# Router of a mixture-of-experts step: the last tile's expert rows on GpSimd, its logits earlier, and one-hot slot rows in two wide operations

### What does this kernel compute?

```python
def _hier_moe(h, w_group, w_expert, w_gate, w_up, w_down):
    t = h.reshape(B * L, D)
    p_group = softmax(t @ w_group)
    g_sel, p_g = argmax(p_group), max(p_group)
    e_logits = (t @ w_expert).reshape(-1, N_GROUPS, EXP_PER_GROUP)
    e_in = einsum('tg,tge->te', one_hot(g_sel, N_GROUPS), e_logits)
    top_v, top_i = lax.top_k(e_in, TOP_K)
    w_top = softmax(top_v) * p_g
    ...
    hid = silu(einsum('td,edf->tef', t, w_gate)) * einsum('td,edf->tef', t, w_up)
    out = einsum('tef,efd->td', hid * combine[:, :, None], w_down)

xs = _layer_norm(ALPHA * xs + m_lat[2] * ys, ln_g[l, 0], ln_b[l, 0])
moe_in = _modulate(xs, m_lat[3], m_lat[4])     # x * (1 + scale) + shift
```

### What does the change do?

The two operations that make tile 4's expert rows go from VectorE to GpSimd, where they stand in front of that tile's store. VectorE then takes the logits of tile 4 right behind those of tile 3. The ten narrow operations that made a one-hot row times its payload become two wide ones without the payload, one for each choice, and one more operation multiplies the payload into the pair rows. TensorE's ten products wait for the two wide operations.

```diff
@@ GpSimd
+                def last_expert_rows():
+                    pool.wait_ge(ln_normed, 10 * l + 5)
+                    pool.wait_ge(d_hst[0], 16 * (3 * l + 2))
+                    pool.wait_ge(h_ready, 5 * l + 4)
+                    chain(nc.gpsimd.tensor_tensor(HB[:, 0, :], X[:, 4, :], R4[:, 1, :], ALU.mult))
+                    nc.gpsimd.tensor_tensor(HB[:, 0, :], HB[:, 0, :], R3[:, 1, :], ALU.add).then_inc(h_ready, 1)
+
                 for t in range(NT):
+                    if t == 4:
+                        last_expert_rows()
                     pool.wait_ge(h_ready, 5 * l + t + 1)
                     pool.dma_start(HD[t * 128:(t + 1) * 128, :], HB[:, t % 2, :]).then_inc(d_hst[t % 2], 16)
@@ VectorE
                     chain(V.tensor_tensor(HB[:, b, :], X[:, t, :], R4[:, g, :], ALU.mult))
-                    if t < 4:
-                        shifted_rows(t)
-
-                def shifted_rows(t):
-                    b, g = t % 2, (0 if t < 4 else 1)
                     V.tensor_tensor(HB[:, b, :], HB[:, b, :], R3[:, g, :], ALU.add).then_inc(h_ready, 1)
@@
                 logits(3)
-                expert_rows(4)
                 logits(4)
                 choose(3, 2)
@@
                 V.tensor_tensor(ex, m2, m1, ALU.subtract).then_inc(rt_exp_in, 1)
-                shifted_rows(4)
                 V.memset(NXB[:, 0:1], 0.0)
@@
-                for i in range(2 * NT):
-                    V.tensor_scalar(HOT[:, i, :], const("iota_h"), INPAIR[:, i:i + 1], PAY10[:, i:i + 1], ALU.is_equal,
-                                    ALU.mult).then_inc(rt_hot, 1)
+                chain(V.tensor_tensor(PAIR, PAIR, PAY10.unsqueeze(2).to_broadcast([128, 2 * NT, NCOL]), ALU.mult))
+                for k in range(2):
+                    V.tensor_tensor(HOT[:, NT * k:NT * k + NT, :], const("iota_h").unsqueeze(1).to_broadcast([128, NT, 128]),
+                                    INPAIR[:, NT * k:NT * k + NT].unsqueeze(2).to_broadcast([128, NT, 128]), ALU.is_equal).then_inc(rt_hot, 1)
@@ TensorE
                 for i in range(2 * NT):
-                    pe.wait_ge(rt_hot, 2 * NT * l + i + 1)
+                    pe.wait_ge(rt_hot, 2 * l + i // NT + 1)
                     ins = T.matmul(ps("tb", l)[:, 0:NCOL], HOT[:, i, :], PAIR[:, i, :],
                                    start=(i == 0), stop=(i == 2 * NT - 1))
```

### Where does the old version spend its time?

The page is one execution under the profiler, slowest core; times in us unless marked ns, Lnnn a source line. Parts: engine busy times, 40 slices in busy tenths (PEclk is TensorE's granted clock), DMA queues, the critical chain, the costliest instruction groups (busy, mean ns, idle before and its releaser), DMA issues.

```text
span 1298.4 us, 17510 instructions
## 1 busy us (share of the span) xinstructions
PE 1197.1 (92%) x6755; PEld 682.6 (53%) x6755; DVE 598.1 (46%) x1173; ACT 352.1 (27%) x695; POOL 193.5 (15%) x189
## 2 busy tenths in 40 slices
PE   5999999999999989999999868999999999999774
PEld 2554555545546677455555435755555555555431
DVE  2213333310136666857332217079986866322218
ACT  1333444421214543212122115311023111121122
POOL 1000000010000001231332120800000333232220
PEclk9999999999999999998999898999999998999977
DMA  9504467873110205816799959021114338999873
GB/s 350 204 28 173 151 242 253 283 256 136 66 62 10 74 9 208 325 70 254 309 409 408 407 206 359 23 90 65 66 65 183 141 147 309 407 410 407 347 265 138
DMA packets 99666, 269.79 MB, mean 208 GB/s; under 512 B 12811, under 2 KB 15154, under 8 KB 98690
## 3 DMA queue, kind: packets, MB, share of 16 engines
q1 hardware_dynamic: 81904, 228.26, 46.7%
q0 software_dynamic: 17360, 40.31, 8.5%
q10 hardware_dynamic: 322, 0.12, 0.0%
HBM read 257.68 MB, written 31.93 MB: 223 GB/s over the span
## 4 chain that ended last, share of the span: by engine, by line
PE 76%; DMA 7%; DVE 6%; SPq 5%; ACT 3%; issue 2%; ACTq 0%; POOL 0%; POOLq 0%; DVEq 0%
PE ps L2284 17%; PE ps L2295 14%; PE ps L2796 8%; PE ps L2174 4%; PE ps L2813 3%; DMA ln_rows<-in_moe_w_up 3%; PE ps L2436 3%; PE ps L2599 3%; PE ps L2784 2%; SPq L710 2%; PE ps L2580 2%; SPq L708 2%; PE ps L2403 2%; PE ps L2226 1%; DMA scratch<-expert_rows 1%
## 5 line engine op out<-in xcount | busy, mean ns | idle before, releaser
L2284 PE MATMUL ps<-h_cm,weights 128*128 128x512 f32 (+1 forms) x832 | 226.8, 434 | 0.0
L2284 PEld LDWEIGHTS ps<-h_cm,weights 128*128 128x128 f32 x832 | 126.3, 191 | 104.0 <-issue 103.7
L2295 PE MATMUL ps<-weights,mix_cm 128*128 128x512 f32 x256 | 112.2, 595 | 0.0
L1768 DVE SCALAR_TENSOR_TENSOR scratch<-scratch,taps_cm 128x655 f32<-128x655 f32 x120 | 101.5, 897 | 2.5 <-ACT scratch L1324 1.0
L2295 PEld LDWEIGHTS ps<-weights,mix_cm 128*128 128x128 f32 x256 | 47.9, 190 | 56.5 <-issue 56.4
L2066 DVE TENSOR_TENSOR scratch<-ps,scratch 128x128 f32<-128x128 f32 x38 | 11.1, 291 | 142.3 <-ACT scratch L1372 142.3
L2295 PE MATMUL ps<-weights,h_cm 128*128 128x512 f32 (+1 forms) x208 | 71.4, 502 | 0.0
L2796 PE MATMUL ps<-weights,scratch 128*64 128x256 f32 x384 | 70.1, 395 | 0.2 <-DMA weights<-in_moe_w_up 0.2
L1441 DVE COPY mod_parts<-ps 128x512 f32<-128x512 f32 x24 | 16.6, 690 | 94.0 <-PE ps L2174 94.0
L1696 DVE SCALAR_TENSOR_TENSOR mix_cm<-mix_cm,gate_rows,ps 128x128 f32<-128x128 f32 x152 | 46.0, 345 | 25.1 <-PE ps L2544 23.0
L921 POOL DMA_INDIRECT expert_rows<-scratch,gather_scatter_rows x32 | 31.9, 998 | 158.3 <-ACT scratch L1362 98.9
(11 more groups left out here) (451 smaller groups left out, 2149.0 us busy)
## 6 DMA issues: line engine op xcount, KB each, us to landing
weights<-in_mod_w SPq DMA_DIRECT2D x13, 2048.0 KB, 8.4
x_tm<-in_mod_w SPq DMA_DIRECT2D x10, 2048.0 KB, 8.6
weights<-in_moe_w_gate SPq DMA_DIRECT2D x24, 512.0 KB, 11.1
weights<-in_moe_w_up SPq DMA_DIRECT2D x24, 512.0 KB, 13.5
weights<-in_moe_w_down SPq DMA_DIRECT2D x24, 512.0 KB, 15.3
scratch<-in_moe_w_down SPq DMA_DIRECT2D x21, 512.0 KB, 13.3
weights<-in_ab_w_in SPq DMA_DIRECT2D x5, 2048.0 KB, 12.9
weights<-in_cd_w_in SPq DMA_DIRECT2D x5, 2048.0 KB, 18.5
```

Of the source, the lines that this page charges most:

```text
L1768: ins = V.scalar_tensor_tensor(out=CO[:, j, 0:655], in0=UP[:, j, k:k + 655], scalar=CW[:, 4 * k + j:4 * k + j + 1], in1=CO[:, j, 0:655], o ...
L2284: ins = T.matmul(ps(*name)[:, a:b], w[:, k, col:col + 128], HT[:, k, a:b], start=(k == 0), stop=(k == KD - 1))
L2295: ins = T.matmul(ps(*name)[:, at:at + w.shape[2]], src[:, k, t * 128:t * 128 + 128], w[:, k, :], start=(k == 0), stop=(k == KD - 1))
```

### How fast was the old version?

| | |
|---|---|
| median of 3 runs | 1297.8 us (1297.08 to 1301.81) |
| profiled execution, its own time | 1300.3 us |
| its span | 1298.4 us |
| TensorE matmul busy | 1197.1 us (92%) |
| VectorE busy | 598.1 us (46%) |
| ScalarE busy | 352.1 us (27%) |
| GpSimd busy | 193.5 us (15%) |
| chain that ended last | PE 76%, DMA 7%, DVE 6%, SPq 5%, ACT 3%, issue 2% |

### Faster or slower?

The edit cost 0.52% of the run time.

The changed kernel took 1305.03 us (median of 4 runs, 1303.78 to 1306.00) against 1297.73 us before (4 runs): 7.3 us more between the medians, and a ratio over all runs of 1.0052, 95% interval 1.0037 to 1.0067. The profiled execution after took 1304.74 us (span 1302.8 us). The profiled execution before was, at 1300.3 us, 2.6 us above its own median, so the two spans differ by only 4.4 us.

A forecast was written before the change was run, and what follows sets the result against it. The prediction took each layer's one router, a serial chain of waits, as the bound on the path concerned. Two layers of +3, -1.5 and +0.7, or 4.4 us, gave 1302 us, range 1297.5 to 1309.

The forecast's parts named there:

- the mechanism: In each router, VectorE operations reading two SBUF tensors wait for GpSimd's moved pair (2.4 to 2.7 us each), delaying tile 4's choice.
- The likeliest class: Time within 0.5% of the kernel before, chance 0.73; faster had 0.04 and slower 0.23.
- +3 for the wait: In each layer's router, tile 4's choice, and with it the counts, come some 3 us later.
- -1.5 for the gather: The gather's 5.03 us run against the weight stream's end; 3 us later it may need 3 to 4; 1.5 a layer returns.
- +0.7 for the clock: TensorE waits over 3 us before the counts; slower clock-keeping matmuls cost 0.7 us a layer, up to 3 more.
- 0.4 us a layer for the earlier logits: Tile 4's first row operation (1.24 us) leaves VectorE's path; logits still wait for TensorE's product, so only 0.4 us a layer.
- the one-hot rows gain nothing: VectorE starts them at about 617.6, but TensorE is in clock-keeping matmuls until 619.23; products then take their own 2.16 us.

### Why was the prediction right, and where its terms were off?

The forecast was 1302 us, most likely within 0.5% of before; measured were 1305.03 us against 1297.73 us, a ratio of 1.0052 (1.0037 to 1.0067). The direction, the mechanism and the range held. The likeliest class is left undecided, since the interval lies on both sides of 1.005. The sum was 2.9 us short: of its three terms a layer, +3 for the wait, -1.5 for the gather and +0.7 for the clock, the first was 0.5 us too large, and the other two came out about 1 us worse each. The range of 11.5 us took that in.

The main cause is the hold on VectorE. GpSimd's two operations of 2.35 us each, on two SBUF tensors, held up the VectorE operations beside them that read two tensors from SBUF, so VectorE got one turn between them, and the choice of experts went on when the second had ended. VectorE's scan over the chosen experts, which the counts wait for, ended 12.09 and 12.08 us after the start of ScalarE's last copy, where it had ended after 9.55 and 9.56: 2.5 us in each of two routers. The forecast said some 3 us. With only the move and the early logits, and the narrow one-hot rows back, the kernel took 1306.00 us; with tile 4's rows alone back on VectorE the held operations went from 1.02 and 2.17 us to 0.27 and 0.18, the scan ended 0.28 and 0.63 us earlier than in the kernel before, and the kernel took 1300.48 us. The Trainium skill, page "SBUF — State Buffer", section "Who interferes with whom", says the same: a VectorE instruction with two SBUF inputs contends with a GpSimd instruction that reads SBUF, and one with at most one SBUF input, outside the 2-port performance modes, does not. The trace agrees: the operation that had one input in PSUM took 0.26 us while GpSimd worked, and the two that had both in SBUF took 1.01 and 2.16 us.

The forecast counted 0.4 us a layer for the earlier logits, though not in its sum. That was right for the logits, which began 0.2 and 0.6 us earlier, and worth nothing: in the kernels with the move the scan ended after 12.08 to 12.10 us in all six routers profiled, although TensorE's product for tile 4 took from 1.98 to 3.63 us in them. The end of GpSimd's pair sets the time, not the start of the logits.

That the one-hot rows gain nothing was right: changed alone they gave 1298.35 us, ratio 1.0006 (0.9990 to 1.0023). The products start when TensorE leaves the sixteen passes of its clock-keeping matmuls (eight matmuls, two records each in the trace), and the wide rows were ready before.

The clock term was mis-sized. The forecast gave it 0.7 us a layer, up to 3, and worked neither out; it took a gap of about 1 us for what lowers the clock, but gaps of 1.26 and 1.45 us ahead of the counts cost nothing there. TensorE's gap before the counts grew from 0.4 to 2.9 and 3.1 us; behind it the clock was 0.55 and 0.73 in the counts and 0.50 in the first passes, the counts took 1.80 and 1.40 us instead of 1.03, and the passes 7.78 and 8.19 us instead of 6.87: 1.7 us in each layer. The kernel before with half as wide clock-keeping matmuls ahead of the counts, so with a gap of 2.5 us or more and no hold on VectorE, was slower by a ratio of 1.0027 (1.0011 to 1.0042; 2.5 us between the medians). Two more clock-keeping matmuls in the gap brought the changed kernel from 1305.03 to 1301.56 us, though in the profile of that kernel the passes were back at 6.87 us in one router only.

The step that failed is what was to come back. The gather had taken 5.03 us against the end of the weight stream, and the forecast let it win back 1.5 us a layer by coming later. The gather itself did as forecast: the first transfer landed 3.4 us after its issue instead of 5.0 in layer 0, and 3.3 instead of 4.9 in layer 1. But the experts no longer waited for it. TensorE's fourteen clock-keeping passes, which the forecast left out, ended 6.11 us after the products, and the turning of the first gathered block (its transpose on TensorE) started 0.3 us behind them. Before, they ended 0.8 us ahead of the first turn in layer 0 (628.28 against 627.5 us), so no more than about that could come back: 0.5 and 0.3 us did.

Summed from the two profiles: 2.5 + 1.7 - 0.5 in layer 0 and 2.5 + 1.7 - 0.3 in layer 1, or 7.6 us, against 7.3 us between the medians. That the two are so near is in part luck: outside the routers the seven profiles differ by more than that whatever the kernel (599.3 to 601.7 us up to the start of the last copy in layer 0, 438.1 to 441.4 us from the first turn to the last copy in layer 1), and the two profiled spans differ by only 4.4 us.

What stays open: the kernel before itself varies between 1294.45 and 1302.48 us over 25 runs. One profile of a kernel without the move had a 2.06 us gap and slow passes in one router, so the clock may be behind a part of that; another part lies outside the routers, as the stretches just named show. Neither was followed up.

### What carries over to other kernels?

Work taken off VectorE and given to GpSimd is not off VectorE's path when both read SBUF at the same time: look at which of VectorE's operations in that stretch read two SBUF tensors, however small, for each can wait for almost a whole GpSimd operation (here 2.16 of 2.34 us). When a wait in front of TensorE grows, price the slower clock behind it too, from rows of the same kernel at both levels. And before counting on a transfer that will land sooner, look for the second wait at the same place: here fourteen passes of filler work took over at once.

### What did the runs show of the hardware that was not expected?

Filler work that is meant to keep TensorE's clock up can undo itself. When the clock rose early, the same filler was done sooner, left a longer gap, and the clock was low again where it mattered: with the clock at 1.00 five clock-keeping matmuls took 4.54 us, where three at 0.50 had taken 5.47, and a gap of 4.57 us was left. Gaps of 0.40, 0.41, 0.59, 1.26 and 1.45 us ahead of the counts were followed by sixteen passes in 6.87 us; gaps of 2.06, 2.50, 2.92, 2.93, 2.95, 3.06, 4.57 and 5.03 us by 7.66, 8.90, 7.92, 7.78, 9.13, 8.19, 8.66 and 8.41 us. A wait of 1.13 us ahead of the one-hot products was followed by a clock of 0.50 in one router, one of 1.14 us in the other router of the same kernel was not. And a wait of 1.11 us ahead of tile 4's product was followed by 0.94 and then 0.50 in the kernel before (602.8 to 604.0 and 604.0 to 605.3 us), but by 1.00 in layer 1 of the kernel with five clock-keeping matmuls. So the length of the gap just before is not all that counts; the runs do not show what else does.

GpSimd's spans were sharp here. The Trainium skill, page "Perfetto Trace Analysis", section "GPSIMD Engine Instruction", advises to treat a GpSimd instruction's span in a profile as unreliable; in this trace VectorE's held operations ended at 604.69 and 607.08 us, GpSimd's own at 604.64 and 607.06 us.
